# GpSimd's queue order and the turn of a group's sample inputs in a Mamba-2 state update, inside a two-layer decoder kernel

**Trace summary.** How to read it: one execution, slowest core, us unless ns; L and a number is a source line. 1 busy time by engine, 2 the same in 40 slices (tenths; PEclk the granted TensorE clock), 3 DMA queues, 4 the chain that set the end, 5 groups by cost and what they waited for, 6 DMA issues and landing times.

```text
span 3068.8 us, 60261 instructions
## 1 busy us (share of the span) xinstructions
PE 3009.0 (98%) x25064; PEld 2940.7 (96%) x25064; DVE 1978.0 (64%) x2508; ACT 1623.7 (53%) x1735; POOL 175.4 (6%) x317
## 2 busy tenths in 40 slices
PE   9999999999999999999999999999999999999997
PEld 9999899999999999999998888899999999999997
DVE  5454454677656656667767787777686566556665
ACT  4435575545444445444656666775454444445553
POOL 1010100000000000000002222210000000000000
PEclk9999999999999999999999999999999999999998
DMA  7465667544444446544457887875444444455452
GB/s 281 181 235 209 225 220 271 199 149 165 178 186 183 166 182 214 186 165 178 179 216 234 282 281 247 287 249 193 178 161 178 192 177 171 183 202 181 178 191 84
DMA packets 100667, 614.99 MB, mean 200 GB/s; under 512 B 12912, under 2 KB 13184, under 8 KB 39456
## 3 DMA queue, kind: packets, MB, share of 16 engines
q1 hardware_dynamic: 68688, 498.17, 43.3%
q0 software_dynamic: 31824, 114.61, 11.3%
HBM read 575.44 MB, written 37.28 MB: 200 GB/s over the span
## 4 chain that ended last, share of the span: by engine, by line
PE 85%; DVE 6%; DMA 4%; ACT 2%; issue 2%; POOL 0%; DVEq 0%; POOLq 0%; SPq 0%; ACTq 0%
PE acc L653 27%; PE acc L654 27%; PE acc L655 26%; DMA hi_plain<-xds 2%; DVE lo L563 2%; DMA out_ssms<-x 1%; ACT hi L553 1%; DVE x L1806 1%; PE aux L2120 1%; DVE xl L1819 1%; DVE x L1814 1%; PE aux L2469 0%; ACT xh L1213 0%; DVE x L1973 0%; PE aux L2450 0%
## 5 line engine op out<-in xcount | busy, mean ns | idle before, releaser
L653 PE MATMUL acc<-xh,hi 128*128 128x264 f32 x7552 | 2179.2, 289 | 8.3 <-DVE xl L1819 3.6
L654 PE MATMUL acc<-xl,hi 128*128 128x264 f32 x7552 | 2148.1, 284 | 0.0
L655 PE MATMUL acc<-xh,lo 128*128 128x264 f32 x7552 | 2140.2, 283 | 0.0
L653 PEld LDWEIGHTS acc<-xh,hi 128*128 128x128 f32 x7552 | 1424.3, 189 | 32.3 <-issue 21.4
L654 PEld LDWEIGHTS acc<-xl,hi 128*128 128x128 f32 x7552 | 1424.7, 189 | 1.8
L655 PEld LDWEIGHTS acc<-xh,lo 128*128 128x128 f32 x7552 | 1421.3, 188 | 0.0
L563 DVE TENSOR_TENSOR lo<-raw,hi 128x2048 fp32r<-128x2048 f32 x473 | 1077.7, 2287 | 377.6 <-ACT hi L553 377.0
L553 ACT ACTIVATE hi<-raw 128x2048 fp32r<-128x2048 f32 x473 | 897.7, 1907 | 506.2 <-DMA raw<-in_w 323.6
L552 ACT ACTIVATE xh<-pj 128x1056 fp32r<-128x1056 f32 x144 | 156.0, 1083 | 340.9 <-PE acc L655 282.9
L560 DVE TENSOR_TENSOR xl<-pj,xh 128x1056 fp32r<-128x1056 f32 x144 | 180.7, 1255 | 203.4 <-ACT hi L553 200.8
L1529 DVE SCALAR_TENSOR_TENSOR stage<-acc,par,stage 128x255 f32<-128x255 f32 x352 | 168.9, 480 | 23.1 <-DVE stage L1529 21.9
(11 more groups left out here) (287 smaller groups left out, 1625.8 us busy)
## 6 DMA issues: line engine op xcount, KB each, us to landing
raw<-in_w SPq DMA_DIRECT2D x473, 1024.0 KB, 4.9
x<-in_ssm POOLq DMA_DIRECT2D x32, 512.0 KB, 5.9
out_ssms<-x POOLq DMA_DIRECT2D x32, 512.0 KB, 7.4
x<-in_ret POOLq DMA_DIRECT2D x16, 512.0 KB, 5.4
out_rets<-x POOLq DMA_DIRECT2D x16, 512.0 KB, 4.2
x<-in_ck POOLq DMA_DIRECT2D x16, 512.0 KB, 3.9
x<-in_cv POOLq DMA_DIRECT2D x16, 512.0 KB, 5.3
pj<-cumd POOLq DMA_DIRECT2D x32, 256.0 KB, 5.9
```

The source lines that it names most:

```text
L653: pe.matmul(out, hi[:, s, w], xh[:, a, :], start=kc == 0 and k == 0, stop=False)
L654: pe.matmul(out, hi[:, s, w], xl[:, a, :], start=False, stop=False)
L655: m = pe.matmul(out, lo[:, r, w], xh[:, a, :], start=False, stop=kc == ph.kc - 1 and k == CK - 1)
```

**Timings so far.**

| | before |
| --- | --- |
| time, median of 3 runs | 3062.48 us (3059.36 to 3064.31) |
| profiled execution, its own time | 3070.45 us |
| profiled execution, span | 3068.8 us |
| TensorE matmul busy | 3009.0 us (98%) |
| VectorE busy | 1978.0 us (64%) |
| ScalarE busy | 1623.7 us (53%) |
| GpSimd busy | 175.4 us (6%) |
| mean granted TensorE clock | 0.993 |
| loads of a unit's states (in_ssm), 32 of 512 KB | 5.9 us from issue to landing |
| stores of a unit's states (out_ssms), 32 of 512 KB | 7.4 us from issue to landing |

**Reference program.**

```python
def _ssd_mixer(x, h0, conv0, w_in, ...):
    proj = x @ w_in
    z, xbc, dt_raw = jnp.split(proj, [SSM_D_INNER, SSM_D_INNER + SSM_CONV_DIM], axis=-1)
    xbc, conv_new = _causal_dwconv(xbc, conv0, conv_w, conv_b)
    xbc = jax.nn.silu(xbc)
    xs, bm, cm = jnp.split(xbc, ...)
    dt = jax.nn.softplus(dt_raw + dt_bias)
    y, h = _ssd_scan(xs, dt, a, bm, cm, d_skip, h0)
...
def _ssd_scan(x, dt, a, bm, cm, d_skip, h0):
    ...
    to_end = jnp.exp(cum[:, :, -1:] - cum) * dtc
    contrib = jnp.einsum('bcjgs,bcjge,bcjgep->bcgeps', bc, to_end, xf)
    chunk_decay = jnp.exp(cum[:, :, -1])
    def step(h, inp):
        cd, ct = inp
        return h * cd[..., None, None] + ct, h
    ...
```

**Modification.** GpSimd's loop over units issues the input load for the next unit's first sample first, then the decay load, then the state load (before: state load, decay load, input load). Its store of the next group's inputs moves from the end of the group's fourth unit to the end of its third. To that end the turn of those inputs ("st", TensorE and VectorE) moves from step 22 to step 14 of the group, and the turn of B ("bt", TensorE and ScalarE) from step 12 to step 22. For the first group both keep their steps.

```diff
+INPUT_UNIT = 2
-YT_AT, HS_AT, BT_AT, CB_AT, ST_AT, XT_AT, LAST_YT = 4, 8, 12, 20, 22, (24, 26), 24
+YT_AT, HS_AT, CB_AT, XT_AT, LAST_YT = 4, 8, 20, (24, 26), 24
+def bt_at(g):
+
+    return 12 if g < 0 else 22
+
+
+def st_at(g):
+
+    return 22 if g < 0 else 14
...
             for u in range(units):
+                if u + 1 < units:
+                    input_load(2 * u + 2)
                 if u + 2 < units:
+                    decay_load(u + 2)
                     if u >= 1:
                         state_load(u + 2)
-                    decay_load(u + 2)
-                if u % 4 < 3:
-                    input_load(2 * u + 2)
                 pool.wait_ge(R["state_new"], 2 * (u + 1))
                 pool.dma_start(d["ssms"][u], hbuf[u % 3]).then_inc(R[f"state_out{u % 3}"], 16)
-                if u % 4 == 3 and u + 1 < units:
-                    inputs_out(u // 4 + 1)
-                    input_load(2 * u + 2)
                 if u + 1 < units:
                     input_load(2 * u + 3)
+                if u % 4 == INPUT_UNIT and u + 4 < units:
+                    inputs_out(u // 4 + 1)
                 if u % 4 == 1:
```

More of the change, by code:

```diff
@@ L214, in misc_uses @@
                 order.append(("hs", g))
-            if r == BT_AT and -1 <= g < G - 1:
+            if r == bt_at(g) and -1 <= g < G - 1:
                 order.append(("bt", g + 1))
@@ L218, in misc_uses @@
                 order.append(("cb", g + 1))
-            if r == ST_AT and -1 <= g < G - 1:
+            if r == st_at(g) and -1 <= g < G - 1:
                 order.append(("st", g + 1))
@@ L2536, in ssd_side @@
                 if -1 <= g < G - 1:
-                    if r == BT_AT:
+                    if r == bt_at(g):
                         group_b(g + 1)
@@ L2540, in ssd_side @@
                         group_cb(g + 1)
-                    if r == ST_AT:
+                    if r == st_at(g):
                         group_samples(g + 1)
```

**Outcome.** Run time went down by 0.55%.

The changed kernel takes 3045.84 us (median of 5 runs, 3042.63 to 3047.37) against 3062.47 us for the kernel before (5 runs, 3057.33 to 3064.31). The ratio is 0.9945, with a 95% interval of 0.9932 to 0.9959: 16.6 us faster. The profiled execution has a span of 3044.3 us and a mean granted TensorE clock of 0.995 (before: 3068.8 us and 0.993).

What follows compares the result with a forecast made beforehand. The prediction took TensorE to set the pace in the state-space stage, busy 52.21 of 56 us. Recovered waits of 14.4 us plus 1 us of clock gave 3062.5 - 15.4, about 3047 us, range 3039 to 3059.

Steps and rivals of the forecast that it cites:

- TensorE's wait of 19.2 us: State-space stage: TensorE waits 19.2 us in ten waits for the prompt heads' weights from VectorE, mostly from late input loads.
- three quarters: Share of TensorE's 19.2 us wait taken as recovered, 14.4 us; the rest stays with VectorE's own bursts.
- Why the inputs were late: GpSimd's queue: last renewal, store of states for 8.66 us, state load needing it, then the input load, 6.64 us more.
- At a group's border the early write of the inputs takes its wait off the path: The write of the next inputs comes eight steps, some 16 us, sooner and so leaves the path.
- State loads later, but two units ahead, so aging doesn't wait: State loads start a little later but two units ahead, some 28 us, so VectorE's aging should not wait.
- The predicted way to the slow side: Late state loads make VectorE's aging wait 1 us per 32 units: about 3075 us; slower by over 0.2%, chance 0.05.
- The granted clock, 1 us: TensorE's granted clock, 0.94 in the profiled stretch, should fall less often when waits go; worth 1 us.

**Why the prediction held in time and direction, and where its steps were off.**

The prediction was 3047 us, faster, with a range of 3039 to 3059; measured were 3045.84 us.

The main cause of the gain is that TensorE no longer waits for the prompt heads' weights. VectorE makes them in its program order, behind the renewal of the sample states, and the renewal stood waiting for a broadcast input. That input was late because its load stood in GpSimd's queue behind two other loads, each with a wait that the input didn't need. The kernel before was traced twice: in the first trace (span 3068.8 us) TensorE waited 19.2 us for those weights, in the second (span 3062.9 us) 16.1 us. In the changed kernel it waits 1.3 us. With the queue's order changed alone and the turn of the inputs at its old step, the kernel took 3052.01 us against 3063.18 us; with the early turn alone and the old order it took 3060.43 us, not to be told from no change.

VectorE's part of it shows in the first trace of the kernel before. Its timeline (start us, us, instruction, idle before and what ended it):

```profile
1698.64 0.75 DVE L1982 SCALAR_TENSOR_TENSOR x<-hi_plain,pj,x 128x512 f32<-128x512 f32 x1 [3.81 <-DMA hi_plain<-xds]
...
1701.50 0.55 DVE L1965 TENSOR_TENSOR raw<-raw 128x384 f32<-128x384 f32 x1
...
1704.17 0.55 DVE L1965 TENSOR_TENSOR raw<-raw 128x384 f32<-128x384 f32 x1
1704.64 0.74 DVE L1982 SCALAR_TENSOR_TENSOR x<-extra,pj,x 128x512 f32<-128x512 f32 x1
```

and TensorE's at the same place:

```profile
1704.86 0.65 PE L2469 MATMUL aux<-raw,x 128*64 128x256 f32 x4 [2.11 <-DVE raw L1965]
```

The renewal with the unit's first input (hi_plain) waits 3.81 us; the two weights of line 1965 come behind it, and the product that needs both starts 2.11 us late. The renewal with the second input (extra) comes only behind the weights. The Trainium skill, page "PSUM — Partial Sum Buffer", section "Engine vs sequencer instructions", says that the queues of ScalarE, VectorE and GpSimdE are strictly first in, first out; these rows agree.

Point by point:

- TensorE's wait of 19.2 us, mostly late input loads handed on through VectorE. This held: eight of the ten waits, 17.1 of the 19.2 us, follow a late input load. The prediction took three quarters of it as recovered; the traces show 93% (17.9 of 19.2 us; 14.8 of 16.1 us, 92%, in the second trace). What didn't come out is that VectorE's own wait would go: it moved from the first input of a unit (29.6 to 0.6 us) to the second (5.5 to 21.5 us), which stands behind the weights.
- Why the inputs were late: the prediction named one chain, the store of a unit's states, the state load that needs it, the input load. This step missed the larger half. The decay load's wait for ScalarE stood ahead of the input load as well: in the first trace, followed back along the chain that ended last, it held the input load ahead of four of TensorE's ten waits, 10.8 of the 19.2 us (3.46 + 2.11 + 3.22 + 2.05). The chain that the prediction named held it ahead of four others, 6.3 us (1.89 + 1.13 + 0.99 + 2.25). Put back ahead of the input load in the changed kernel, the decay load alone gave 3053.76 us and the state load alone 3049.26 us, with 6.5 and 6.9 us of TensorE's wait for the weights. The rows for the decay load were in the trace of the kernel before, in GpSimd's timeline ahead of the renewal that waited 3.81 us:

```profile
1684.37 0.54 POOL L842 DMA_DIRECT2D x<-in_ssm  x1
1689.72 0.54 POOL L834 DMA_DIRECT2D pj<-cumd  x1 [4.81 <-ACT raw L1341]
1690.25 0.54 POOL L857 DMA_DIRECT2D hi_plain<-xds  x1
```

  The state load leaves at once there. The decay load waits 4.81 us for ScalarE, and only then the input load leaves, to land 8.4 us later. The prediction read one unit of the chain, in the middle of a group, and took it for all.
- At a group's border the early write of the inputs takes its wait off the path. Taken by itself this was wrong: with the early turn alone GpSimd waited 45 us less for the turned inputs, 40 us more at the decay load and 19 us more at the state load. Together with the new order it helps: 3052.01 us with the order alone, 3045.84 us with both; those two were not timed side by side, and their ratios to the kernel before have intervals that overlap (0.9955 to 0.9976, and 0.9932 to 0.9959), so its size, some 6 us, is less sure.
- State loads later, but two units ahead, so aging doesn't wait. This held: the median state load took 7.4 us to land instead of 5.9, and VectorE's waits show none for it. The predicted way to the slow side, 1 us of waiting in each of 32 units, didn't appear.
- The granted clock, 1 us. Too small. In the second trace of the kernel before two windows of 20 us had a clock of 0.91, at most 2 x 20 x 0.09 = 3.6 us; in the first, four had 0.91 and one 0.83, at most 10.6 us; in the changed kernel all had 1.00. In each of those windows TensorE had waited, in the second trace 2.53 us ahead of the product at 1823 us and 2.86 us ahead of the one at 1871 us. The clock (the sixth figure) fell to the lower of its two levels, 1.2 of 2.4 GHz, just behind the wait:

```profile
1821.00:1823.00 2.00, 0.00 (x0) 0.00 (x0) 2.00 (x3) 0.26 (x1) 0.00 (x0) 1.00 0.99 381
1823.00:1825.00 2.00, 1.76 (x14) 1.53 (x15) 1.97 (x7) 1.94 (x6) 0.95 (x2) 0.88 0.54 188
1825.00:1827.00 2.00, 2.00 (x17) 1.65 (x20) 1.96 (x4) 0.57 (x2) 0.12 (x1) 0.50 0.76 287
1827.00:1829.00 2.00, 2.00 (x23) 1.57 (x15) 2.00 (x2) 1.69 (x1) 1.02 (x2) 0.77 0.98 150
```

  Not every wait does this: behind one of 2.20 us in the same trace, ahead of the product at 1703 us, the clock stayed at 1.00, and behind one of 1.89 us in the first trace it fell. The Trainium skill, page "TensorE: Matmul & The Clock Gate", section "HAM oscillation — how this bites in real kernels", tells the same way round: an engine that waits for data between its batches is slowed and begins the next one slow. The windows in which the clock fell agree.

The sum closes on the second trace: all of TensorE's waits in the stage fall from 16.9 us (16.1 + 0.5 + 0.3) to 3.3 us, 13.6 us; with at most 3.6 us of clock that is 17.2 us, and the stage became 17.5 us shorter, the kernel 16.6 us. So the closeness of the total is in part luck, because errors met: the wait recovered more than three quarters, but from a start that was lower (16.1 rather than 19.2 us) in an ordinary execution, and the clock added what was missing. That the remaining wait of VectorE, 21.5 us for the second input of a unit, costs TensorE so little was read from the rows and not tried by itself; the kernel with the order alone shows the same, with 29.9 us of that wait and 4.2 us of TensorE's for the weights.

**What to carry to other kernels.**

A queue that issues transfers in program order makes each one wait for the waits of all ahead of it. Where a wait ends in "DMA", look at what the issuing queue stood waiting for before it issued that transfer, at several places of the period and not at one, and order the queue by when its waits end and when its data is needed. Bringing the producer forward can be worth nothing while another wait in the same queue sets the moment of the issue: here 45 us less at one wait came back as 40 us more at the decay load and 19 us more at the state load.

**What the runs showed that was not expected.**

Two traces of the same kernel differed by a third of the change's effect: spans of 3068.8 and 3062.9 us, TensorE's waits of 19.2 and 16.1 us, five and two windows with a lower clock. A wait's total from one trace is itself a sample.

VectorE's total wait for inputs says little about TensorE's. In the first trace of the kernel before it was 35.1 us, 29.6 of it for the first input of a unit, and TensorE waited 19.2 us for the weights. With the order alone it was 35.5 us, 29.9 of it for the second input, and TensorE waited 4.2 us for them. The total of an engine's waiting doesn't tell its price; the instructions that follow it before the next hand-over do.
